# A two-block model kernel: the output rows of the first mixture's experts 0 to 6 are stored to DRAM and fetched per token, in place of a spread on TensorE after each expert

### What is the reference?

```python
def moe_swiglu(h, router_w, w_gate, w_up, w_down):
    t = h.reshape(B * S, D)
    logits = t @ router_w
    top_v, top_i = lax.top_k(logits, TOP_K)
    top_w = jax.nn.softmax(top_v, axis=-1)
    gates = jnp.sum(jax.nn.one_hot(top_i, N_EXPERTS) * top_w[..., None], axis=1)
    y = jnp.zeros_like(t)
    for e in range(N_EXPERTS):
        y = y + gates[:, e:e + 1] * swiglu(t, w_gate[e], w_up[e], w_down[e])
...
x = x + g_f[:, None, :] * moe_swiglu(h, ...)
```

### What was edited?

Experts 0 to 6 are no longer spread. ScalarE issues a store of each one's `y` to its block of `rows`. Once the seventh store has landed, GpSimd fetches for every token the rows of its two choices (four indirect transfers of 128 rows x 4 KB) into `hT` and `acc`. VectorE weights the two and adds them, with weight zero where the choice is the last expert; TensorE turns the result in 16 transposes inside the last expert, and VectorE adds it to `x`. Only the last expert keeps a spread, behind all as before, so only its matrix is built and turned (2 transposes in place of 16). `rows` is zeroed over 1024 rows in place of 768.

```diff
@@ class BlockWork, pe_expert @@
-        if not looped and not gates:
-            self.pe_spread(pe, g - 1)
-        pe.wait_ge(*self.acc_done.at(g * 4))
+        if looped:
+            pe.wait_ge(*self.acc_done.at(g * 4))
         if gates:
-            gate_turns(k, m, pe, 0, self.gate_banks)
-            self.pe_project(pe, g, 8, self.up_bank, WIDE, range(4))
-            gate_turns(k, m, pe, 1, self.gate_banks)
-            self.pe_project(pe, g, 8, self.up_bank, WIDE, range(4, DT))
-            pe.wait_ge(*k.counter("turn_out").at(4))
-        else:
-            self.pe_project(pe, g, 8, self.up_bank, WIDE)
+            self.pe_last_gate(pe)
+        self.pe_project(pe, g, 8, self.up_bank, WIDE)
+        if last:
+            self.pe_turn_mixed(pe, 0)
         pe.wait_ge(*self.silu_done.at(g * 6 + 3))
         self.pe_project(pe, g, 16, self.gate_bank, NARROW)
+        if last:
+            self.pe_turn_mixed(pe, 1)
...
+    def pe_last_gate(self, pe):
+        k, m, W = self.k, self.m, self.m.width
+        pe.wait_ge(*k.counter("mask_ready").at(TT))
+        for t in range(TT):
+            mm = k.nc.tensor.transpose(self.gate_banks[0][0:W, t * P:(t + 1) * P], m.pick[:, t, W:2 * W], k.t("ident"))
+        mm.then_inc(*k.counter("turn_done").up())
+
+    def pool_fetch_sums(self, pool):
+        k, m = self.k, self.m
+        pool.wait_ge(*k.counter("sums_stored").at(16 * (m.experts - 1)))
+        for t in range(TT):
+            for r in range(2):
+                k.nc.gpsimd.indirect_dma_start(m.chosen_sums[r][:, t, :], None, k.dram["rows"][:, :],
+                                               bass.IndirectOffsetOnAxis(ap=m.row_int[:, t, r:r + 1], axis=0))\
+                    .then_inc(*k.counter("scattered").up(16))
...
+    def dve_mix_sums(self, dve, link):
+        k, m, v = self.k, self.m, self.k.nc.vector
+        one, two = m.chosen_sums
+        dve.wait_ge(*k.counter("scattered").at(2 * 32 * TT))
+        for t in range(TT):
+            link(v.tensor_scalar(one[:, t, :], one[:, t, :], m.row_w[:, t, 0:1], None, ALU.mult))
+            v.scalar_tensor_tensor(one[:, t, :], two[:, t, :], m.row_w[:, t, 1:2], one[:, t, :], ALU.mult, ALU.add)\
+                .then_inc(*k.counter("rows_mixed").up())
+
+    def pe_turn_mixed(self, pe, t):
+        k, one = self.k, self.m.chosen_sums[0]
+        pe.wait_ge(*k.counter("rows_mixed").at(t + 1))
+        for q in range(2):
+            if t > 0:
+                pe.wait_ge(*k.counter("rows_added").at(q + 1))
+            for i in range(4):
+                mm = k.nc.tensor.transpose(self.gate_banks[q][:, i * P:(i + 1) * P],
+                                           one[:, t, (4 * q + i) * P:(4 * q + i + 1) * P], k.t("ident"))
+            mm.then_inc(*k.counter("rows_turned").up())
+
+    def dve_add_mixed(self, dve, gate):
+        k = self.k
+        for t, q in itertools.product(range(TT), range(2)):
+            dve.wait_ge(*k.counter("rows_turned").at(2 * t + q + 1))
+            for i in range(4):
+                own = k.xT[:, 4 * q + i, t * P:(t + 1) * P]
+                last = k.nc.vector.scalar_tensor_tensor(own, self.gate_banks[q][:, i * P:(i + 1) * P],
+                                                        gate[:, 4 * q + i:4 * q + i + 1], own, ALU.mult, ALU.add)
+            last.then_inc(*k.counter("rows_added").up())
+
+    def act_store_sums(self, act, g):
+        act.wait_ge(*self.y_ready.at(g * 2 + 2))
+        W = self.m.width
+        self.k.nc.scalar.dma_start(self.k.dram["rows"][g * W:(g + 1) * W, :], self.m.y[:, :])\
+            .then_inc(*self.k.counter("sums_stored").up(16))
@@ stage_blocks, VectorE @@
-            pick_rest(k, m, 1, link)
-            gate_slots(k, m, dve)
+            main.dve_last_gate(dve, link)
+            main.dve_row_weights(link)
...
             for g in range(G):
-                if g > 0:
-                    main.dve_collect(dve, g - 1)
                 if g + 1 == G:
-                    dve.wait_ge(*main.acc_done.last())
-                    add_gated(link)
-                main.dve_expert(dve, g, g + 1 == G)
+                    main.dve_mix_sums(dve, link)
+                main.dve_expert(dve, g, g + 1 == G,
+                                (lambda: main.dve_add_mixed(dve, residual_gate)) if g + 1 == G else None)
@@ the dense stage ahead, zeros @@
-                for i in range(MOE_ROWS // P):
+                for i in range((MOE_ROWS + T) // P):
```

More of the change, by code:

```diff
@@ L220 @@
           "counts_done": "state_done", "totals_done": "y_done", "zeroed": "forget_moved", "rows_placed": "forget_step",
-          "rows_arrived": "x_arrived"}
+          "rows_arrived": "x_arrived", "sums_stored": "ada_arrived", "rows_mixed": "kk_step", "rows_turned": "z_done",
+          "rows_added": "z_out"}
 class Core:
@@ L1594, in pe_expert @@
         pe.wait_ge(*self.turned_ready.at(g * 6 + 3))
+        if gates:
+            pe.wait_ge(*k.counter("turn_out").at(1))
+        if last:
+            pe.wait_ge(*k.counter("rows_added").at(4))
         for j in range(32, 46):
@@ L1614, in act_expert, with dve_last_gate @@
             if gates and c == 0:
-                for t in range(TT):
-                    gate_out(k, m, act, t, self.gate_banks)
+                act.wait_ge(*k.counter("turn_done").at(1))
+                k.nc.scalar.activation(m.gate_t[0:m.width, m.experts - 1, :], self.gate_banks[0][0:m.width, 0:T],
+                                       ACT.Copy).then_inc(*k.counter("turn_out").up())
+    def dve_last_gate(self, dve, link):
+        k, m, e, W = self.k, self.m, self.m.experts - 1, self.m.width
+        pick_slots(k, m, slice(e, e + 1), link)
+        for t in range(TT):
+            k.nc.vector.tensor_tensor(m.pick[:, t, W:2 * W], m.pick[:, t, e * W:(e + 1) * W],
+                                      m.gates[:, t, e:e + 1].broadcast_to([P, W]), ALU.mult)\
+                .then_inc(*k.counter("mask_ready").up())
@@ new lines, in dve_row_weights @@
+    def dve_row_weights(self, link):
+        m, v = self.m, self.k.nc.vector
+        line = float((m.experts - 1) * m.width) + 0.5
+        for r, w in enumerate(("w1", "w")):
+            link(v.scalar_tensor_tensor(m.row_w[:, :, r:r + 1], m.row_at[:, :, r:r + 1], line, m.small[w][:, :, :],
+                                        ALU.is_lt, ALU.mult))
+    def dve_mix_sums(self, dve, link):
+        k, m, v = self.k, self.m, self.k.nc.vector
+        one, two = m.chosen_sums
+        dve.wait_ge(*k.counter("scattered").at(2 * 32 * TT))
+        for t in range(TT):
+            link(v.tensor_scalar(one[:, t, :], one[:, t, :], m.row_w[:, t, 0:1], None, ALU.mult))
+            v.scalar_tensor_tensor(one[:, t, :], two[:, t, :], m.row_w[:, t, 1:2], one[:, t, :], ALU.mult, ALU.add)\
+                .then_inc(*k.counter("rows_mixed").up())
@@ L1618, in act_sums_out @@
+    def act_store_sums(self, act, g):
[3 more added lines that the diff above has]
+            .then_inc(*self.k.counter("sums_stored").up(16))
     def act_sums_out(self, act, g, y_ready):
+        if not self.looped and g > 0:
+            act.wait_ge(*self.k.counter("sums_stored").at(16 * g))
         act.wait_ge(*self.loads.done(45, g))
@@ L1626, in dve_sums_out @@
     def dve_sums_out(self, dve, g, y_ready):
+        if not self.looped and g > 0:
+            dve.wait_ge(*self.k.counter("sums_stored").at(16 * g))
         dve.wait_ge(*self.loads.done(45, g))
@@ L1664, in dve_collect, with dve_expert @@
                                            acc[:, 2 * q:2 * q + 2, :], ALU.add).then_inc(*self.acc_done.up())
-    def dve_expert(self, dve, g, last):
+    def dve_expert(self, dve, g, last, between=None):
         v, m = self.k.nc.vector, self.m
         for c in range(2):
+            if c and between is not None:
+                between()
             dve.wait_ge(*self.loads.done(15 + 16 * c, g))
@@ L1715, in stage_blocks @@
     final_ready, final_used = S("final_ready"), S("final_used")
-    main_primed = [main.hidden_ready, main.turned_ready, main.acc_done]
+    main_primed = [main.hidden_ready, main.turned_ready]
     more_primed = [first.hidden_ready, first.turned_ready, first.acc_done]
@@ L1756, in _ @@
                         .then_inc(*S("scattered").up(16))
+            main.pool_fetch_sums(pool)
         @block.tensor
@@ L1803, in _ @@
                     main.act_sums_out(act, g, main.y_ready)
+                    main.act_store_sums(act, g)
             nc.scalar.activation(k.rstd[:, 0, 0:1], k.t("eps"), ACT.Sqrt)
@@ L1889, in _ @@
             for t in range(DT):
-                dve.wait_ge(*main.spread_done.at((G - 1) * 4 + t // 2 + 1))
+                dve.wait_ge(*main.spread_done.at(t // 2 + 1))
                 v.scalar_tensor_tensor(k.xT[:, t, :], tail_bank[t // 2][:, (t % 2) * T:(t % 2 + 1) * T],
@@ L2226, in __init__ @@
             self.row_at, self.row_int = sb("row_at", [P, TT, 2]), sb("row_int", [P, TT, 2], I32)
-            self.spare_row = sb("spare_row", [P, TT, 1])
```

(3 more changed lines are left out.)

### Where does the old version spend its time?

The page is one execution under the profiler, slowest core; times in us unless marked ns, Lnnn a source line. Parts: engine busy times, 40 slices in busy tenths (PEclk is TensorE's granted clock), DMA queues, the critical chain, the costliest instruction groups (busy, mean ns, idle before and its releaser), DMA issues. The chain is left out here.

```text
span 2441.3 us, 47578 instructions
## 1 busy us (share of the span) xinstructions
PE 2247.7 (92%) x21976; PEld 1372.1 (56%) x21976; DVE 706.9 (29%) x1290; ACT 321.1 (13%) x720; POOL 19.4 (1%) x17
## 2 busy tenths in 40 slices
PE   6999999999999999999999999999999997676776
PEld 5778888877634444353535343688889862221221
DVE  6763222336410101011111112345475431111110
ACT  2331000134100000000000000243132110000000
POOL 1000000100000000000000000000000000000000
PEclk9999999999999999999999999999999998887777
DMA  9558555702699999999999999333300479999998
GB/s 398 236 241 320 218 215 199 319 1 110 246 393 401 389 390 403 385 407 377 413 375 417 373 413 373 146 136 131 143 10 4 166 303 421 421 421 421 421 421 365
DMA packets 109824, 728.82 MB, mean 299 GB/s; under 512 B 12560, under 2 KB 15920, under 8 KB 34992
## 3 DMA queue, kind: packets, MB, share of 16 engines
q1 hardware_dynamic: 109040, 723.57, 74.1%
q0 software_dynamic: 576, 2.10, 0.2%
HBM read 719.30 MB, written 6.29 MB: 297 GB/s over the span
## 5 line engine op out<-in xcount | busy, mean ns | idle before, releaser
L1557 PE MATMUL bank<-ring,moe_xg 128*32 128x512 f32 (+1 forms) x6144 | 582.2, 540 | 6.1 <-DVE moe_acc L1662 5.5
L1557 PEld LDWEIGHTS bank<-ring,moe_xg 128*32 128x32 f32 x6144 | 198.3, 110 | 381.8 <-issue 371.4
L1568 PE MATMUL bank<-ring,moe_turned 128*32 128x256 f32 x5376 | 291.5, 379 | 0.0
L1568 PEld LDWEIGHTS bank<-ring,moe_turned 128*32 128x32 f32 x5376 | 174.6, 110 | 117.2 <-issue 3.1
L1116 PE MATMUL bank<-h_chan,ring 128*128 128x256 f32 x896 | 195.6, 379 | 1.4 <-ACT h_chan L502 1.4
L1116 PEld LDWEIGHTS bank<-h_chan,ring 128*128 128x128 f32 x896 | 170.2, 190 | 24.7 <-issue 1.6
L1983 PE MATMUL bank<-ring,late 128*32 128x512 f32 x696 | 118.1, 777 | 57.8 <-DMA ring<-stream 57.8
L2426 PE MATMUL bank<-h_chan,ring 128*128 128x256 f32 x672 | 148.0, 380 | 1.9 <-DVE h_chan L2531 1.9
L1673 DVE TENSOR_TENSOR moe_hidden<-moe_silu,bank 128x512 f32<-128x512 f32 (+1 forms) x48 | 26.9, 616 | 400.9 <-PE bank L1557 400.9
L2426 PEld LDWEIGHTS bank<-h_chan,ring 128*128 128x128 f32 x672 | 127.0, 190 | 23.0 <-issue 6.3
L1983 PEld LDWEIGHTS bank<-ring,late 128*32 128x32 f32 x696 | 17.2, 121 | 153.6 <-DMA ring<-stream 133.9
(11 more groups left out here) (458 smaller groups left out, 2178.1 us busy)
## 6 DMA issues: line engine op xcount, KB each, us to landing
ring<-stream SPq DMA_DIRECT2D x257, 1024.0 KB, 21.1
ring<-wide SPq DMA_DIRECT2D x240, 1024.0 KB, 8.1
ring<-wide SPq DMA_DIRECT2D x128, 768.0 KB, 6.5
late<-stream SPq DMA_DIRECT2D x47, 1024.0 KB, 27.0
ada_slots<-stream SPq DMA_DIRECT2D x28, 1024.0 KB, 7.2
h_chan<-stream SPq DMA_DIRECT2D x9, 1024.0 KB, 26.1
rows<-zeros SPq DMA_DIRECT2D x6, 512.0 KB
moe_x_rows<-rows SPq DMA_DIRECT2D x28, 96.0 KB, 6.6
```

The costliest lines, as they stand in the source:

```text
L1557: mm = self.k.nc.tensor.matmul(banks[r][i * TILE:(i + 1) * TILE, 0:width], self.m.xg[:, r, t * TILE:(t + 1) * TILE], w[:, i, :], start=(t ...
L1568: mm = self.k.nc.tensor.matmul(self.sum_bank[r][q * TILE:(q + 1) * TILE, :], self.m.turned[:, r, n * TILE:(n + 1) * TILE], w[:, f2, q * T: ...
```

### How long did it take before?

| | before |
|---|---|
| median of 3 runs | 2445.23 us (2440.88 to 2446.69) |
| the profiled execution's own time | 2443.33 us |
| its span in the trace | 2441.3 us |
| TensorE busy | 2247.7 us, 92% |
| VectorE busy | 706.9 us, 29% |
| ScalarE busy | 321.1 us, 13% |
| GpSimd busy | 19.4 us, 1% |

### Faster or slower?

New time over old: 0.987, so faster.

| | before | after |
|---|---|---|
| median | 2445.58 us (4 runs) | 2412.32 us (4 runs, 2410.81 to 2414.49) |
| ratio to before | | 0.987, 95% interval 0.9858 to 0.9882 |
| the profiled execution's span | 2441.3 us | 2409.8 us |
| TensorE busy | 2247.7 us | 2223.1 us |
| VectorE busy | 706.9 us | 689.6 us |

What follows compares the result with a forecast made beforehand. TensorE was taken to bound the mixture, with the transfers next; seven spreads removed save 33 us, less some 2 us for transfer shortfalls, leaving 31 us and 2414 us, range 2405 to 2430.

Steps and rivals of the forecast that it cites:

- 3.9 us and a wait of 0.8 us a spread, 33 us in all: TensorE in the mixture: seven spreads removed, 4.7 us each with the wait behind, save 33 us, all on the path.
- 18 transposes in place of 16: TensorE: 18 transposes replace the 16 that turned all gates, at about nothing more.
- VectorE's collections lie off the path: VectorE in the mixture: the spreads' collections, 16.6 us, go too, but off the path.
- The store and the gathers are done in time: Last expert: sums, store, gathers and VectorE's mixing take 25 to 30 us; TensorE asks only after about 43 us.
- 414 GB/s are wanted, close under 421, so the transfers keep up: Mixture's transfers: 44.8 MB in a 108 us period want 414 GB/s; the last stage streams at 421.
- Some 2 us off: Mixture's transfers: fourteen slots of lead cover small shortfalls, so only some 2 us come off the gain, leaving 31 us.
- The way to the other side: Mixture's transfers stay at 394 GB/s, period 113.8 us, with a late gather: about 2455 us; slower given 0.05.

### Why was the prediction right, and where its argument was not?

**The main cause** is TensorE's own time. The mixture is bound by TensorE, and the seven spreads stood in its stream: their 56 matmuls, put back alone into the changed kernel, cost 25.9 us, and the wait for VectorE's collection behind each, taken out alone of the kernel before, was worth 5.4 us. Together that is 31.3 of the measured 31.8 us, each part known to 3 to 4 us.

**"3.9 us and a wait of 0.8 us a spread, 33 us in all": right.** The trace of the changed kernel gives the same. TensorE's busy time in the mixture rose from 109.22 to 110.00 us in 110, and from the first expert's down projection to the last one's end the mixture became 31.5 us shorter, or 33.7 with the 2.2 us that 16 new transposes take in the last expert. Up to that first down projection the first expert became 1.7 us shorter, for the 14 transposes that it no longer does. That 18 transposes in place of 16 cost about nothing more was right.

**"VectorE's collections lie off the path": right.** The kernel before, with all collections kept and only TensorE's wait for them moved, gained 5.4 us, which is the 5.5 us of waits in its trace and no more.

**"The store and the gathers are done in time": right, with less room than the sum said.** The prediction gave the sums, the store, the gathers and VectorE's mixing 25 to 30 us, and 43 us until TensorE asks. The last hand-over in the changed kernel's timeline (start us, duration, engine, line; idle before and releaser in brackets):

```profile
1413.10 2.56 DVE L1707 COPY moe_y<-bank 32x256 f32<-32x256 f32 x6 [31.88 <-PE bank L1569]
...
1415.69 0.32 ACTq L1689 DMA_DIRECT2D rows<-moe_y  x1
...
1423.68 0.97 POOL L1643 DMA_INDIRECT h_chan<-rows,moe_row_int  x1 [773.29 <-DMA rows<-moe_y]
...
1427.45 0.93 POOL L1643 DMA_INDIRECT moe_acc<-rows,moe_row_int  x1 [0.30 <-issue]
...
1444.76 0.76 DVE L1660 TENSOR_SCALAR h_chan<-h_chan,moe_row_w 128x1024 f32<-128x1024 f32 x1 [29.11 <-DMA moe_acc<-rows,moe_row_int]
1445.55 1.28 DVE L1661 SCALAR_TENSOR_TENSOR h_chan<-moe_acc,moe_row_w,h_chan 128x1024 f32<-128x1024 f32 x1
...
1454.09 1.09 PE L1671 MATMUL bank<-tab_sb,h_chan 128*128 128x128 f32 x8
```

VectorE's copies start at 1413.1, the fetch can start at 1423.7, and VectorE can mix only when the last gather is down, at 1444.8; the first half of the tokens is ready at 1446.8 and TensorE asks for it at 1454.1, 7 us later. The 25 to 30 us were 34 for the first half of the tokens and 36 for both, and the 43 us were 41. The four gathers landed in 10 to 17 us beside weight slots that took 22 to 24 us. The page "DMA: Bandwidth & Descriptors" of the Trainium skill, section "Queues, rings and completion order", says that each DMA engine goes round the queues that have work for it, packet by packet; this trace agrees in that the gathers and the store, on queues of their own, did not stand behind the backlog of weights.

**"414 GB/s are wanted, close under 421, so the transfers keep up": the outcome was right and the step wrong.** TensorE never waited for a slot, but the transfers did not keep up. Two windows of the changed kernel, 870 to 980 us in the third expert and 1310 to 1415 us in the last but one (GB/s in 40 slices of the window where shown), and the same two of the kernel before:

```profile
GB/s 417 417 413 430 419 419 414 304 328 258 381 422 409 417 422 413 418 422 413 429 423 423 417 420 414 417 423 426 417 423 417 411 420 423 420 420 417 423 420 405
DMA packets 7183, 44.95 MB, mean 409 GB/s; under 512 B 812, under 2 KB 1196, under 8 KB 3340
...
ring<-wide SPq DMA_DIRECT2D x31, 1024.0 KB, 13.5
```

```profile
DMA packets 6850, 42.52 MB, mean 405 GB/s; under 512 B 775, under 2 KB 1159, under 8 KB 3303
...
ring<-wide SPq DMA_DIRECT2D x29, 1024.0 KB, 25.8
```

```profile
ring<-wide SPq DMA_DIRECT2D x29, 1024.0 KB, 7.9
...
ring<-wide SPq DMA_DIRECT2D x27, 1024.0 KB, 7.9
```

They move 405 to 409 GB/s, and a 1 MB slot lands in 13.5 us in the first and 25.8 us in the second; in the kernel before it was 7.9 us in both. From the second expert on each one pushes the landings of its slots back by 2.1 to 3.1 us, 2.8 in the mean. The 421 GB/s came from a stage in whose trace no packet lies between 512 B and 8 KB. Here the row loads interrupt: the three slices at 304, 328 and 258 GB/s are the 8 us in which 384 KB of rows come in packets of 1 KB, while the others stand near 418. What covered the shortfall is the ring's lead alone, the time by which the 14 slots of weights are asked for ahead of their use. How little of it was left is shown by the changed kernel with 12.6 MB of reads added that nobody uses: it took 2441.7 us, 30 us more, with waits of TensorE for weight slots from the fourth expert on, where a transfer side with slack would have shown no difference. With TensorE waiting, its 1 MB slots landed in 28.5 us, and that is the whole lead; the changed kernel is at 25.8 us in its seventh expert. By these numbers about one more expert of this size would have used the lead up, and from there the transfers would have set the period; that was not run.

How far the transfers fall back per expert is only half explained. TensorE's period is 108.4 us, and 44.83 MB at 409 GB/s are 109.6, a lag of 1.2 us. In the trace, though, from the second expert on, the first slot of each lands 110.6 to 112.8 us behind that of the one before. Why that is longer than the bytes and the rate give was not found.

**"Some 2 us off": the size was right by luck, and the place was not.** The prediction took them off for short waits on transfers, and there was none. They went at the mixture's end, 2.4 us between the last down matmul and the next stage. There the changed kernel loads a function table of ScalarE in front of the last copies, which the kernel before had done at 1508 us, long ahead. First the kernel before, then the changed one:

```profile
1508.42 1.28 ACT L1622 ACT_TABLE_LOAD   x1
...
1557.39 2.56 DVE L1629 COPY moe_y<-bank 32x256 f32<-32x256 f32 x6 [33.37 <-PE bank L1568]
...
1560.66 6.67 PE L1788 MATMUL bank<-moe_gate_t,moe_y 96*128 96x256 f32 x16 [3.34 <-DVE moe_y L1629]
```

```profile
1523.81 1.28 ACT L1698 ACT_TABLE_LOAD   x1 [50.17 <-PE bank L1569]
1523.84 2.56 DVE L1707 COPY moe_y<-bank 32x256 f32<-32x256 f32 x6 [33.44 <-PE bank L1569]
1525.11 2.32 ACT L1698 ACTIVATE moe_y<-bank 32x256 f32<-32x256 f32 x6
...
1529.19 6.89 PE L1869 MATMUL bank<-moe_gate_t,moe_y 96*128 96x256 f32 x16 [5.49 <-issue]
```

The load takes 1.28 us and brings ScalarE's last copy to 1527.4, 1.0 us behind VectorE's; TensorE then starts 1.8 us behind the last copy where it was 0.7 before. Those two are 2.1 of the 2.4 us; the first is the load, the second, listed as issue, stays open. The page "ScalarE: Activation LUTs" of the Trainium skill, section "What ACT_TABLE_LOAD costs", gives about 1283 ns for the load, and the trace agrees. The page adds about 1380 ns of drain to every switch; this trace shows none, for the copies start 1.30 us after the load does.

**The way to the other side** that the prediction named, transfers held at their 394 GB/s of before, and a late gather, together about 2455 us, did not come: the 394 were what TensorE asked for, not what the queue could do, and the rate rose to 409.

### What carries over to other kernels?

When one engine is busy 109 of 110 us through a stage, work taken off it comes back as time almost one for one, and its price can be read from the rows beforehand: 33 us read, 31.8 measured. Then look at the second resource by the time from issue to landing, not by whether anybody waits yet: a landing time that grows from expert to expert, here to 25.8 us in the seventh expert, is a lead being spent, and the stage's length decides whether it lasts. Take the rate that can be had from a stretch with the same mix of packets, not from the best stretch of the trace.

### What did the runs show of the hardware that was not expected?

While row loads came in packets of 1 KB, the whole stream was slower: for the 8 us in which 0.39 MB of rows arrived, the 16 DMA engines were shown busy throughout and the rate was about 300 GB/s, against 418 around it. At the difference that is about 1 MB not moved, more than twice the rows' own bytes; that the packets' size is the reason was not tested. And transfers on a second queue passed the backlog: in the changed kernel with added reads, weight slots landed in 28.5 us and the added 1 MB reads on ScalarE's queue in 12 to 18 us.
